# Moving the two prompt tiles of attention from the end to between the third and fourth latent tile

**Profile.** How to read it: one execution, slowest core, us unless ns; L and a number is a source line. 1 busy time by engine, 2 the same in 40 slices (tenths; PEclk the granted TensorE clock), 3 DMA queues, 4 the chain that set the end, 5 groups by cost and what they waited for, 6 DMA issues and landing times. The chain is left out here.

```text
span 2939.9 us, 46131 instructions
## 1 busy us (share of the span) xinstructions
PE 2670.1 (91%) x18134; PEld 2512.6 (85%) x18134; DVE 1402.4 (48%) x2321; ACT 1040.6 (35%) x1801; POOL 602.0 (20%) x488
## 2 busy tenths in 40 slices
PE   7999999799989999638999868889999999999999
PEld 3898999688888889627777668889999999999999
DVE  4565331257657767348988733442222243222222
ACT  4222332234433433137887632322222222222211
POOL 1001222443434342233332221200111000111100
PEclk9999999889979999659999989999999999999999
DMA  5324664433354342320000055322222233222232
GB/s 204 145 80 132 217 219 160 131 99 104 89 154 117 88 115 66 118 86 10 17 11 15 16 195 179 110 86 79 71 71 79 77 110 94 78 73 78 68 93 70
DMA packets 196795, 294.22 MB, mean 100 GB/s; under 512 B 82928, under 2 KB 121872, under 8 KB 195088
## 3 DMA queue, kind: packets, MB, share of 16 engines
q1 hardware_dynamic: 193744, 276.15, 30.0%
q10 hardware_dynamic: 2880, 15.73, 1.6%
HBM read 228.28 MB, written 63.52 MB: 99 GB/s over the span
## 5 line engine op out<-in xcount | busy, mean ns | idle before, releaser
L277 PE MATMUL f_ps<-mf_h_hi,mf_w_hi 128*128 128x320 f32 x1408 | 435.1, 309 | 1.4 <-PEq L1984 1.4
L277 PE MATMUL f_ps<-mf_h_hi,mf_w_lo 128*128 128x320 f32 x1408 | 435.1, 309 | 0.0
L277 PE MATMUL f_ps<-mf_h_lo,mf_w_hi 128*128 128x320 f32 x1408 | 435.1, 309 | 0.0
L2417 DVE TENSOR_TENSOR mf_w_lo<-mf_w_raw,mf_w_hi 128x1024 fp32r<-128x1024 f32 (+1 forms) x135 | 188.9, 1399 | 431.7 <-ACT mf_w_hi L2269 431.5
L277 PE MATMUL proj_ps<-h_hi,w_hi 128*128 128x320 f32 x896 | 282.9, 316 | 6.0 <-DVE w_lo L571 5.6
L277 PE MATMUL proj_ps<-h_lo,w_hi 128*128 128x320 f32 x896 | 278.1, 310 | 0.0
L277 PE MATMUL proj_ps<-h_hi,w_lo 128*128 128x320 f32 x896 | 277.9, 310 | 0.0
L277 PEld LDWEIGHTS f_ps<-mf_h_hi,mf_w_hi 128*128 128x128 f32 x1408 | 264.4, 188 | 1.6 <-issue 1.6
L277 PEld LDWEIGHTS f_ps<-mf_h_lo,mf_w_hi 128*128 128x128 f32 x1408 | 264.4, 188 | 0.0
L277 PEld LDWEIGHTS f_ps<-mf_h_hi,mf_w_lo 128*128 128x128 f32 x1408 | 264.4, 188 | 0.0
L2343 POOL TENSOR_TENSOR f_ff_lo<-f_ff_f,f_ff_hi 128x640 f32 (+1 forms) x44 | 69.3, 1575 | 783.4 <-ACT f_ff_hi L2269 783.4
(11 more groups left out here) (321 smaller groups left out, 6386.1 us busy)
## 6 DMA issues: line engine op xcount, KB each, us to landing
mf_w_raw<-w_up_dram SPq DMA_DIRECT2D x88, 512.0 KB, 3.5
w_raw<-w_in_dram SPq DMA_DIRECT2D x48, 512.0 KB, 4.4
w_ada_raw<-w_ada_dram SPq DMA_DIRECT2D x16, 1024.0 KB, 5.1
mf_w_raw<-w_mix_dram SPq DMA_DIRECT2D x32, 512.0 KB, 5.0
mf_w_raw<-w_down_dram SPq DMA_DIRECT2D x32, 448.0 KB, 3.3
delta_t<-delta_tile ACTq DMA_DIRECT2D x10, 1024.0 KB, 6.8
decay_t<-g_rows SPq DMA_DIRECT2D x40, 256.0 KB, 4.7
kq_t<-delta_t SPq DMA_DIRECT2D x20, 512.0 KB, 4.2
```

The source lines that it names most:

```text
L277: ins = nc.tensor.matmul(out, w(k), a(k), start=(first and n == 0 and q == 0), stop=(last and n == len(ks) - 1 and q == 2))
L2417: nc.vector.tensor_tensor(wlo[:, slot, 0:nk], raw[:, slot, 0:nk], whi[:, slot, 0:nk].bitcast(F32), ALU.subtract).then_inc(E[half]["lo"], 1)
```

**Old kernel.**

| what | value |
|---|---|
| time, median of 3 runs | 2943.56 us (2940.72 to 2955.83) |
| profiled execution | 2941.67 us, span 2939.9 us |
| attention, 1410 to 1450 us: TensorE, VectorE, ScalarE, GpSimd busy | 36.39, 35.50, 32.06, 10.55 us of 40, granted clock 1.00 |
| 1670 to 1680 us, the same | 6.18, 6.10, 5.13, 3.16 us of 10, clock 1.00 |
| 1680 to 1690 us, the same | 5.89, 5.33, 2.94, 3.52 us of 10, clock 0.86 |
| last low part starts, last output starts (0.45 us long) | 1687.68 us, 1693.67 us |
| mean of one: TensorE turning of four (timeline), ScalarE rounding `t_exps_hi`, VectorE `t_exps_lo` | 0.60, 0.597, 0.689 us |

**Task.**

```python
def block_attention(q, k, v):          # 128 queries at a time, 8 query heads, 2 key heads of 64
    def one_block(q_blk):
        s = jnp.einsum('bqhgd,bkhd->bhgqk', q_blk, k, preferred_element_type=jnp.float32) * scale
        p = jax.nn.softmax(s, axis=-1)
        return jnp.einsum('bhgqk,bkhd->bqhgd', p.astype(v.dtype), v)
...
q = rms_norm(aq.reshape(b, s, N_Q_HEADS, HEAD_DIM), lw['q_norm_g'])
k = rms_norm(ak.reshape(b, s, N_KV_HEADS, HEAD_DIM), lw['k_norm_g'])
if ctx is None:                        # prompt: 256 tokens, keys are its own
    o_a = block_attention(q, k, v)
else:                                  # latent: 1024 tokens
    keys = jnp.concatenate([ctx_k.astype(k.dtype), axial_rope(k)], axis=1)   # 512 + 1024 keys
    vals = jnp.concatenate([ctx_v.astype(v.dtype), v], axis=1)
    o_a = block_attention(axial_rope(q), keys, vals)
```

**Modification.** The list of tiles is built with the two prompt tiles after the third latent one. The preparation times `PREP` are set anew for tiles 3 to 5 (12 positions apart), and the other tiles keep the rule `first_of[t - 1] - LEAD`. The DMA queue's loop of loads and stores is written along the positions instead of tile by tile: a load stands four positions before its tile's preparation, a store at its tile's last output.

```diff
-        TILES = [(2 + i, CTX, 3, True) for i in range(LAT // P)] + [(i, 0, 1, False) for i in range(CTX // P)]
+        LATENT = [(2 + i, CTX, 3, True) for i in range(LAT // P)]
+        TILES = LATENT[:3] + [(i, 0, 1, False) for i in range(CTX // P)] + LATENT[3:]
...
         PREP = {t: first_of[t - 1] - LEAD for t in range(1, len(TILES))}
-        PREP[len(TILES) - 1] = PREP[len(TILES) - 2] + 10
+        for t in range(3, 6):
+            PREP[t] = PREP[2] + 12 * (t - 2)
...
+            def body(p):
+                for t in range(1, len(TILES)):
+                    if max(PREP[t] - 4, -LEAD) == p:
+                        load(t)
+                for t in range(len(TILES)):
+                    if done_at(4 * t + 3) == p:
+                        store(t)
+
             load(0)
-            for t in range(1, len(TILES)):
-                load(t)
-                if t >= 2:
-                    store(t - 2)
-            store(len(TILES) - 2)
-            store(len(TILES) - 1)
+            positions(body)
```

**Estimate beforehand.** The prediction took VectorE (about 89% busy) and TensorE (91%) to fill the 367 us attention stage, with overlap alone changing; 5.6 - 4.0 - 3 + 4.5 gave about +3 us, so 2946 us, range 2936 to 2957.

**After the run.** Run time went up by 0.51%.

The kernel with the prompt tiles in the middle takes 2966.13 us (median of 13 runs, 2958.48 to 2972.58) against 2944.44 us (13 runs, 2932.41 to 2958.57) before. The ratio that the timed rounds give is 1.0051, with a 95% interval of 1.0035 to 1.0066: about 15 us slower (0.0051 x 2944), at the edge of 0.5%. The runs of the kernel before spread over 26 us and those after the change over 14.

The account below looks back on a forecast made before the run.

Parts of the forecast that it names:

- sum of +3 us: Attention stage: 5.6 - 4.0 - 3 + 4.5, about +3 us or 0.1%; within 0.5% had chance 0.85.
- The turn of the ring: Prompt positions: VectorE's copy waits for GpSimd's output; a 0.68 us latent maximum makes 2.98 us about 3.7 us a position.
- 8 x 0.7 = 5.6 us: Eight prompt positions in the middle: each about 0.7 us longer from a latent maximum, 5.6 us more.
- The last seven latent steps without scores ahead: End of attention: about 1.2 us a position instead of 1.77, -4.0 us.
- From the last low part to the next stage's load: End of attention: a latent unit's end takes about 3.5 us, against 6.4 for the last two prompt units: -3 us.
- The preparation among the prompt positions: GpSimd's rotary preparation, over 6.4 us, falls between two outputs VectorE waits for: +4 to 5 us, 4.5 in the sum.
- 5.6 - 4.0 - 3: Attention: longer prompt positions +5.6 us, last seven latent positions -4.0 us, shorter end -3 us.
- The way to a gain: Prompt tail of 27 us: latent scores fill the gaps, preparation hides, about 2935 us; faster by over 0.5% had chance 0.05.
- The one to a loss: Middle of attention: granted clock, 0.86 late in the old tail, falls there, some 10 us; slower by over 0.5%: 0.10.

**Why the prediction was wrong.**

The prediction was 2946 us, with a range of 2936 to 2957 and "within 0.5%" as the likely case, from a sum of +3 us. Measured were 2966.13 us against 2944.44 before, a ratio of 1.0051 (1.0035 to 1.0066), about 15 us. The sums below are read from the traces, over the attention stretch: from the start of the first low part to the issue of the next stage's first weight load. It is 369.1 us before and 385.3 after, 16.2 us more. Positions are counted by their low parts, and the step to a position is the time from the low part before it.

The main cause, about half of the loss: the preparation of the queries of the second latent tile behind the prompt tiles falls among the eight prompt positions. There each position ends a unit, and an output and a diagonal of GpSimd and a wide inverse of VectorE are waited for every 3.6 us, while GpSimd works through 7.5 us of rotary operations in one piece and in order. The shared PSUM bank is claimed by the same preparation too. With that preparation started seven positions later, behind the prompt positions, and nothing else moved, the prompt positions fell from 36.0 to 26.8 us, and everything from position 64 on from 263.4 to 255.0 us: 8.4 of the 16.2 us. The same move made on another spacing of the preparations gave 7.5 us there. This is read from one trace of each kernel; the ratio of the timed runs to before, 1.0035 (1.0009 to 1.0060) with the preparation moved, overlaps that of the change.

Step by step:

- The turn of the ring in a prompt position with a latent maximum in it was put at 3.7 us; an undisturbed one is 3.58 us. That was right, and so was its cause: VectorE is idle 1.21 us in such a turn for an output through two buffers. With four buffers a turn took 2.3 us. The term made of it, 8 x 0.7 = 5.6 us, met the measured 5.7 by luck. It took eight turns of 2.98 us before, where there are seven steps and the first of them is 1.36 us (19.3 us in all), and eight of 3.7 us after, where two are short (26.8 us in all without the preparation). 26.8 less 19.3, and less the latent step of 1.8 us that the eighth replaces, is the 5.7. With the prediction's own figures the count would have given 7.0 us.
- The last seven latent steps without scores ahead were put at 1.2 us each; they take 9.0 us together, 1.28 each. From the last low part to the next stage's load the time fell from 9.1 to 5.7 us, 3.4 us where 3 were predicted. Both were right.
- The preparation among the prompt positions was put at 4 to 5 us, as one wait of VectorE for one output. That wait is there (5.95 us, step of 7.92 us against 2.62 when cleared, 5.3 us of it). Mis-sized was the rest of the term: the step in which the raw queries are turned in the shared bank was 2.9 us longer (6.68 against 3.78), and two steps behind it 1.0 (4.37 and 3.97 against 3.58 and 3.78). These two prices stayed when GpSimd's operations alone were moved. The 9.2 us are the whole difference in the prompt positions; behind them the kernel with the moved preparation is 0.8 us longer, as it pays for it there; after the change the clock reads 0.63 and 0.50 in that place, behind the stall (1507 to 1513 us). The term measured 8.4 us, 3.9 more than the 4.5 in the sum.
- The new places of the other preparations were left out of the sum, without a reason. Three start 12 positions apart where 24 was the rule. Putting only them, with the loads and stores, into the kernel with the prompt tiles at the end made the stretch 3.4 us longer: positions 24 to 64 grew from 71.1 to 78.5 us and the part behind gave 3.9 us back. In two traces where the clock did not fall there, positions 24 to 64 take 76.4 us. With that figure the packing itself costs 1.4 us. The clock falls that come with it cost 3.7 us more in positions 0 to 64 of the trace after the change (122.0 against 118.3 us), and they come and go from run to run. Together that is 5.1 us which the sum does not have.
- What is left is the middle place itself. With the preparations of tiles 3 to 5 packed in both, the kernel with the prompt tiles in the middle and the disturbing preparation cleared away takes 255.0 us from position 64 on, the one with the tiles at the end 252.2 us: 2.8 us worse, against a predicted -1.4 (5.6 - 4.0 - 3). By the steps above, it is not the prompt positions or the end that were missed: the other latent positions, 120 of them, take 213.5 us, 3.2 more than as many do in the kernel with the tiles at the end (224.3 us for 128). The sum put that at nothing. About half of it is the refill: the first four steps behind the prompt positions take 8.6 us, where those of an undisturbed unit take 7.1. What the rest is stays open; one difference is that the kernel with the prompt tiles in the middle has four rotary preparations from position 64 on where the other has two. The idle time of the old tail was not recovered by putting latent work beside it: the turn grew from 2.98 to 3.58 us, by 0.60 us with a maximum of 0.68 us in it, and the idle 1.21 us in it stayed.

The parts add up: 8.4 for the preparation among the prompt positions, 1.4 for the packed ones, 3.7 for the clock in positions 0 to 64, and 2.8 for the place. Against the sum of +3 us these are misses of 3.9, 5.1 (packing and clock) and 4.2 us. The way to a gain that the prediction named (2935 us, the whole idle of the tail filled) did not come, for the same ring. The one to a loss, a falling clock in the middle costing some 10 us, was half right: it fell, but behind waits, and the part that can be told apart is the 3.7 us.

That the two-deep outputs carry most of the damage among the prompt positions is shown from the other side. With four buffers for the output sum and the wide inverse, and every preparation left where the change put it, those positions took 21.7 us instead of 36.0, everything from position 64 on 251.0 instead of 263.4, and the whole kernel 2952.89 us, a ratio to before of 1.0016 (0.9999 to 1.0034). The attention stretch was 369.3 us, that of before, with 3.7 us of the gain from a clock that did not fall in positions 0 to 64. The kernel before was not run with four buffers. And that GpSimd's queue is what blocks is shown by moving its operations alone by three positions: the stall left the step it was in (7.92 to 3.00 us) and came back at 9.60 us four positions on, in front of the next diagonal. The stretch stayed at 385.4 us.

The trace gives GpSimd's rotary preparation, six instructions in five lines, as 7.36 us of spans (1.04 + 1.29 + 1.27 + 1.42 + 2.34), and 7.51 us from the start of the first at 1498.95 to the start of the output behind them at 1506.46. The Trainium skill, "Perfetto Trace Analysis", section "GPSIMD Engine Instruction", says to time such instructions by their start-to-start spacing and not by the reported duration; here the two agree within 2%, so the 7.5 us stand. The prediction's 6.4 us left out the first of them, 1.04 us.

The clock in these gaps reads 0.50 and 1.00, that is 1.2 and 2.4 GHz: four turns took 1.05 us at the low level (1501.18) and 0.60 at the high one (1472.85). The Trainium skill, "TensorE: Matmul & The Clock Gate", section "A second HAM failure mode: psum-queue depth-cycling", describes a kernel whose short idles between groups of matmuls let the clock swing between these two levels; this case's trace agrees, with waits of 1.14 and 3.14 us ahead of low stretches.

**What to carry to other kernels.**

When a group of short units is moved, look at which other work falls into the same positions on each in-order engine, and count the time between two operations that others wait for: a block of 7.5 us has no place where such operations come every 3.6 us, nor one position ahead of any of them. Move the preparations with the tiles, or give the consumers enough buffers (four instead of two took 12.3 us off from position 64 on). The idle time of this stretch was not filled by other work, since that work added to the engine whose program order forms the ring; look for that before counting on idle time.

**What the runs showed that was not expected.**

- The same block of GpSimd operations one position ahead of a diagonal costs the same at three places: steps of 9.59, 9.58 and 9.60 us where about 2 are usual, with 6.41 or 6.42 us of waiting of TensorE for the diagonal.
- TensorE's clock fell behind two short waits, of 0.70 and 1.14 us, in a stretch where the engine is about 90% busy (0.69 from 1394 to 1397 us). It does not in every trace of the same instructions: positions 24 to 64 took 76.4 us in two traces and 77.5 and 79.6 in two others with the same program there.
- Whole runs of one kernel spread over 11 to 27 us, more than the effects looked for. Steps between the same instruction in two traces mostly repeat within 0.02 us where the clock is equal, and the sums here rest on them.
